# Block products in the second and fourth SwiGLU, and modulation pieces, projection banks and weight slots rearranged

## What was changed

The second and fourth SwiGLU get the block products of the third, with weights in other rooms of SBUF. The modulation rounds of the second and third SwiGLU are cut into pieces, two to a group. The filter's steps are placed within the groups of the fourth, and its sums of absolute values are partly added on VectorE before the matmul with ones. In the RWKV mixer the value projection goes to PSUM banks 0 to 3 and the sums to 4 to 7. The expert weights get an eleventh slot, in the room of the constants; their last piece comes in four quarters, and the output rows go out in halves.

```diff
-BLOCKED = (2,)
+BLOCKED = (1, 2, 3)
...
+        def w_rooms(n, g):
+            if n == 3 and g % 2 == 0:
+                return ar(19584, SLOT), gate_w, ar(B0, 3 * QUAD)
+            if n == 1 and g == 0:
+                return gate_w, up_w, None
+            if n == 2:
+                room = ar((1 - g % 2) * 7 * QUAD, 7 * QUAD)
+            else:
+                room = ring[:, 0:7 * QUAD] if g % 2 else ar(0, 7 * QUAD)
+            return room[:, 0:SLOT], room[:, SLOT:2 * SLOT], room[:, 2 * SLOT:]
...
+        def ada_pieces(n, g):
+            if n == 3:
+                return []
+            first = 4 * (ADA_FIRST + NG) + 2 * (NG * (n - 1) + g)
+            return [(q // 4, q % 4) for q in (first, first + 1)]
...
+        FIRST_PRODUCTS = ("p1", "p5", "p6", "p2", "p7", "p4", "p3")
...
@@ TensorE: a group of a blocked SwiGLU, the mixer's projection, the filter @@
                     product(g, 1, "t3", s3)
+                    if n == 3:
+                        filter_step(g, 0)
                     down_half(g - 1, 0)
...
                     product(g, 6, "b22", s4)
+                    if n == 3:
+                        filter_step(g, 1)
                     down_half(g - 1, 1)
...
-                pe.wait_ge(sem("rwkv_rkv"), 3)
                 pe.wait_ge(sem("rwkv_mix"), KT + 5)
-                k_outer(lambda m: half(4, m), 24, r_v, "rkv_slot", kts=range(0, 4))
+                k_outer(lambda m: half(0, m), 24, r_v, "rkv_slot", kts=range(0, 4))
...
-                    for o in range(2):
-                        pe.wait_ge(sem("filter_abs"), o + 1)
-                        for m in range(4):
-                            last = mm(ps[:, 6 + o, :], ones, f_abs[o][:, m * HYW:(m + 1) * HYW], start=m == 0, stop=m == 3)
-                        last.then_inc(sem("filter_l1"), 1)
+                elif i == FILTER_STEPS:
+                    pe.wait_ge(sem("filter_h"), 11 if part else 9)
+                    mm(ps[:, 7, :], ones, f_abs[part][:, 0:HYW], start=True, stop=True).then_inc(sem("filter_l1"), 1)
...
@@ VectorE: a blocked SwiGLU @@
+                def pieces(g, which):
+                    for r, j in ada_pieces(n, g)[which]:
+                        ...
+                        ada_piece(r, j, int(r >= 18), r in (18, 19))
+                        if j == NADA - 1:
+                            ada_kept(r, r in (18, 19))
+
+                pieces(0, slice(0, 2))
                 for g in range(1, NG):
                     def fill(i):
+                        if n == 3:
+                            filter_step(g - FILTER_AT, i)
...
-                        if i == 0 and g <= NADA:
-                            ada_piece(last_round, g - 1, 1)
+                        if i == 0:
+                            pieces(g, slice(0, 1))
+                        elif i == 3:
+                            pieces(g, slice(1, 2))
...
@@ SyncE: the weights of the experts, and the output @@
-            + [ring[:, 0:2 * SLOT], ring[:, 2 * SLOT:], hT_sq[:, :], x_room[:, :]]
+            + [con_room[:, 2 * P + 2 * CAP:]] + [ring[:, 0:2 * SLOT], ring[:, 2 * SLOT:], hT_sq[:, :], x_room[:, :]]
...
             sp.wait_ge(sem("hg_out"), 2)
-            for n in range(2, 6):
+            for n in range(2, 7):
                 expert_load(n)
...
+            n = PER_EXPERT * NE - 1
+            sp.wait_ge(sem("moe_slot"), n - E_RING + 1)
+            for i, name in enumerate([E_LANDED[n % E_RING][0]] + [name for name, _ in LAST_QUARTERS]):
+                sp.dma_start(e_slots[n % E_RING][:, i * D:(i + 1) * D], a["experts"][n, :, i * D:(i + 1) * D]).then_inc(sem(name), 16)
             for tt in range(TT):
-                sp.wait_ge(sem("row_ready"), tt + 1)
-                sp.dma_start(out[tt * P:(tt + 1) * P, :], o_row[:, tt, :]).then_inc(sem("out_stored"), 16)
+                for nn in range(2):
+                    sp.wait_ge(sem("row_ready"), 2 * tt + nn + 1)
+                    sp.dma_start(out[tt * P:(tt + 1) * P, nn * 512:(nn + 1) * 512], o_row[:, tt, nn * 512:(nn + 1) * 512]) \
+                        .then_inc(sem("out_stored"), 16)
```

More of the change, by code:

```diff
@@ L524, in build @@
             + [(name, 16 * (NFFN - len(BLOCKED)) * NG) for name in ("gate_landed", "up_landed")] \
-            + [(f"ring_landed{j}", 4 * SEQ_END + 16) for j in (0, 2, 1, 3)]
+            + [("last_down_landed", 16 * len(BLOCKED))] + [(f"ring_landed{j}", 4 * SEQ_END + 16) for j in (0, 2, 1, 3)]
+        LAST_QUARTERS = (("blocks_landed0", 192 * len(BLOCKED)), ("blocks_landed1", 160 * len(BLOCKED)),
+                         ("start_landed", 48))
         def spread_room(e):
@@ L616, in down, with ffn_group, blocked_ffn, pieces @@
                 sp.dma_start(down_w[:, :], a["ffn_down"][t, :, :]).then_inc(sem("down_landed"), 16)
-            def ffn_group(t, n=0):
-                gate_and_up(t, n)
+            def ffn_group(t):
+                gate_and_up(t)
                 down(t)
-            def blocked_ffn(n):
-                t0 = NG * n
+            def blocked_ffn(n, tables=()):
+                nb = BLOCKED.index(n)
+                t0, g0 = NG * n, LAST * nb
                 def blocks(g):
-                    sp.dma_start(w_room(g)[:, 0:2 * SLOT], a["ffn_blocks"][g, :, :]).then_inc(sem(f"blocks_landed{g % 2}"), 16)
+                    for i, room in enumerate(w_rooms(n, g)[0:2]):
+                        sp.dma_start(room, a["ffn_blocks"][NG * nb + g, :, i * SLOT:(i + 1) * SLOT]) \
+                            .then_inc(sem(f"blocks_landed{g % 2}"), 16)
+                def pieces(g):
+                    for r, j in ada_pieces(n, g):
+                        sp.wait_ge(sem("ada_used"), 4 * r - 3 + j)
+                        sp.dma_start(ada_slot(j).rearrange("p a b -> p (a b)"), a["ada"][4 * r + j, :, :]) \
+                            .then_inc(sem(f"ada_landed{j}"), 16)
+                if n == 1:
+                    sp.wait_ge(sem("gate_used"), NG + 1)
+                    sp.wait_ge(sem("gate_up_ready"), 2 * NG + 1)
+                elif n == 2:
+                    sp.wait_ge(sem("products"), 7 * (g0 - 1) + 2)
@@ L629, in blocked_ffn @@
                 blocks(0)
+                if n == 2:
+                    sp.wait_ge(sem("products"), 7 * g0)
+                else:
+                    sp.wait_ge(sem("proj_slot"), 4 if n == 1 else 8)
                 blocks(1)
+                pieces(0)
+                pieces(1)
                 down(t0)
+                if tables:
+                    sp.wait_ge(sem("x_ready"), 5 * KT)
+                for dst, name in tables:
+                    sp.dma_start(dst, a[name]).then_inc(sem("tables_landed"), 16)
@@ L632, in blocked_ffn @@
                 for g in range(2, NG):
                     if g == 2:
-                        sp.wait_ge(sem("gate_up_ready"), 2 * t0 + 3)
+                        sp.wait_ge(sem("gate_up_ready"), 2 * (t0 - g0) + 3)
                     else:
-                        sp.wait_ge(sem("products"), 7 * (g - 2))
+                        sp.wait_ge(sem("products"), 7 * (g0 + g - 2))
                     blocks(g)
+                    pieces(g)
                     down(t0 + g - 1)
-                sp.wait_ge(sem("products"), 7 * (LAST - 1))
@@ L640, in blocked_ffn @@
[L640 to L646, removed]
+                sp.wait_ge(sem("products"), 7 * (g0 + LAST - 1))
+                sp.dma_start(last_down(n), a["ffn_down"][t0 + LAST, :, :]).then_inc(sem("last_down_landed"), 16)
@@ L648, in load, with ffn @@
+            def ffn(lo, hi):
+                with sp.Fori(lo, hi) as t:
+                    ffn_group(t)
+                    ada_round(t + ADA_FIRST, True)
             def load(seq):
@@ L683, in _ @@
             sp.wait_ge(sem("rwkv_y"), KT)
[L684 to L688, removed]
+            blocked_ffn(3, ((big, "big"), (f_win, "win"), (f_pos, "pos_w"), (f_bias.rearrange("p a b -> p (a b)"), "hy_bias")))
             for seq in range(SEQ_B2, SEQ_B2 + NRING):
+                if seq == SEQ_B2 + NRING - 1:
+                    sp.wait_ge(sem("down_used"), NFFN * NG + 1)
                 load(seq)
@@ L752, in open_banks, with ffn, group @@
                         mm_.then_inc(sem(signals[b]), 1)
[L754 to L761, removed]
+            def ffn(ready):
+                def group(t, final=False):
                     for ft in range(2):
                         if ft == 0:
-                            pe.wait_ge(sem("gate_landed"), 16 * w + 16)
+                            pe.wait_ge(sem("gate_landed"), 16 * t + 16)
                         for kt in range(KT):
[L766 to L770, removed]
+                            last = mm(ps[:, ft, 0:T], gate3[:, kt, ft * P:(ft + 1) * P], h3[:, kt, :],
                                       start=kt == 0, stop=kt == KT - 1)
@@ L794, in second_half @@
                     last.then_inc(sem("down_used"), 1)
[L796 to L828, removed]
@@ L830, in ffn @@
-                group(t0 + NG - 1, final=True)
```

(192 more changed lines are left out.)

202 lines of the change are left out of this document (100 added, 102 removed).

## The computation

```python
for i in range(DEPTH):                       # 2 layers, so four SwiGLUs
    mods = (c_act @ ada_w[i] + ada_b[i]).reshape(B, 3, 3, D_MODEL)
    h = _modulate(x, norm_g[i, 0], mods[:, 0, 0], mods[:, 0, 1])
    x = x + MACARON_W * mods[:, 0, 2][:, None, :] * _swiglu(h, ffn_w_in[i, 0], ffn_w_out[i, 0])
    ...                                      # layer 0: an MLA mixer, layer 1: an RWKV7 mixer
    h = _modulate(x, norm_g[i, 2], mods[:, 2, 0], mods[:, 2, 1])
    x = x + MACARON_W * mods[:, 2, 2][:, None, :] * _swiglu(h, ffn_w_in[i, 1], ffn_w_out[i, 1])
...
sh1, sc1, g1, sh2, sc2, g2 = jnp.split((s_lat @ ada_w[l] + ada_b[l])[:, None, :], 6, axis=-1)
filt = hyena_filter_freqs(...)               # sines, a window, division by the sum of absolute values
...
a = jnp.einsum('becd,edf->becf', xg, w1)     # 16 experts, 32 tokens each, 2048 hidden features
b = jnp.einsum('becd,edf->becf', xg, w3)
y = jnp.einsum('becf,efd->becd', jax.nn.silu(a) * b, w2)
```

## Where the time went without the edit

| what | before |
|---|---|
| median of 3 runs (lowest to highest) | 2609.21 us (2606.45 to 2609.91) |
| the profiled execution, and its span | 2606.16 us, 2604.4 us |
| PE busy | 2216.8 us (85%) |
| DVE busy | 864.5 us (33%) |
| ACT busy | 330.5 us (13%) |
| HBM read | 706.71 MB, 272 GB/s over the span |
| the chain that ended last | PE 60%, DMA 31%, DVE 5%, issue 2%, ACT 2% |

### Its profile

The page is one execution under the profiler, slowest core; times in us unless marked ns, Lnnn a source line. Parts: engine busy times, 40 slices in busy tenths (PEclk is TensorE's granted clock), DMA queues, the critical chain, the costliest instruction groups (busy, mean ns, idle before and its releaser), DMA issues.

```text
span 2604.4 us, 34527 instructions
## 1 busy us (share of the span) xinstructions
PE 2216.8 (85%) x15161; PEld 1547.1 (59%) x15161; DVE 864.5 (33%) x1664; ACT 330.5 (13%) x640; POOL 18.5 (1%) x21
## 2 busy tenths in 40 slices
PE   7999989999999999999999999976756656666665
PEld 6888768888999779888887878721111111111111
DVE  5554735575543564521024339410000000000000
ACT  3001231001000332111002211300000000000000
POOL 2000000000000000000000000000000000000000
PEclk9999999999999999999999999988787887888788
DMA  9999236887334330044342212799999999999997
GB/s 397 373 373 367 98 145 244 353 343 301 147 146 194 114 146 4 37 163 155 134 178 82 74 72 99 289 427 427 428 427 427 428 427 427 428 427 427 427 428 318
DMA packets 68527, 709.70 MB, mean 273 GB/s; under 512 B 7600, under 2 KB 7728, under 8 KB 8496
## 3 DMA queue, kind: packets, MB, share of 16 engines
q1 hardware_dynamic: 68400, 707.79, 66.2%
HBM read 706.71 MB, written 1.05 MB: 272 GB/s over the span
## 4 chain that ended last, share of the span: by engine, by line
PE 60%; DMA 31%; DVE 5%; issue 2%; ACT 2%; SPq 0%; DVEq 0%; ACTq 0%
DMA arena<-in_experts 20%; DMA xT<-in_experts 11%; PE ps L790 9%; PE ps L770 9%; PE ps L777 8%; PE ps L924 6%; PE ps L875 5%; PE ps L1276 4%; PE ps L1060 4%; PE ps L863 3%; PE ps L1508 2%; PE ps L1274 1%; PE ps L733 1%; PE ps L1541 1%; PE ps L957 1%
## 5 line engine op out<-in xcount | busy, mean ns | idle before, releaser
L1508 PE MATMUL ps<-arena 128*32 128x512 f32 x1248 | 199.9, 775 | 127.3 <-DMA arena<-in_experts 126.7
L790 PE MATMUL ps<-hid,arena 128*128 128x256 f32 x1056 | 233.4, 379 | 0.2 <-DVE hid L2129 0.2
L770 PE MATMUL ps<-hT_sq,arena 128*128 128x256 f32 x1024 | 232.3, 380 | 0.8 <-DVE hT_sq L2041 0.8
L777 PE MATMUL ps<-hT_sq,arena 128*128 128x256 f32 x1024 | 231.5, 379 | 0.0
L1589 ACT ACTIVATE arena<-ps 128x512 f32<-128x512 f32 (+6 forms) x186 | 103.2, 563 | 918.3 <-PE ps L1522 325.0
L790 PEld LDWEIGHTS ps<-hid,arena 128*128 128x128 f32 x1056 | 200.6, 190 | 27.9 <-issue 0.6
L770 PEld LDWEIGHTS ps<-hT_sq,arena 128*128 128x128 f32 x1024 | 193.8, 190 | 32.3 <-issue 6.0
L777 PEld LDWEIGHTS ps<-hT_sq,arena 128*128 128x128 f32 x1024 | 194.6, 190 | 26.4
L1508 PEld LDWEIGHTS ps<-arena 128*32 128x32 f32 x1248 | 38.9, 126 | 276.9 <-DMA arena<-in_experts 196.2
L2081 DVE CUSTOM_DVE_ANT_0 hT_sq<-arena 128x1024 f32<-128x1024 f32 x168 | 194.7, 1220 | 0.0
L1541 PE MATMUL ps<-arena 128*32 128x512 f32 x608 | 96.8, 770 | 47.1 <-DMA arena<-in_experts 41.4
(11 more groups left out here) (428 smaller groups left out, 2599.5 us busy)
## 6 DMA issues: line engine op xcount, KB each, us to landing
arena<-in_experts SPq DMA_DIRECT2D x116, 2048.0 KB, 46.2
arena<-in_ada SPq DMA_DIRECT2D x96, 1024.0 KB, 9.7
ring<-in_experts SPq DMA_DIRECT2D x38, 2048.0 KB, 46.0
ring<-in_ring_w SPq DMA_DIRECT2D x51, 1024.0 KB, 4.9
arena<-in_ffn_down SPq DMA_DIRECT2D x44, 1024.0 KB, 4.8
hT_sq<-in_experts SPq DMA_DIRECT2D x19, 2048.0 KB, 46.9
xT<-in_experts SPq DMA_DIRECT2D x19, 2048.0 KB, 46.2
arena<-in_ffn_gate SPq DMA_DIRECT2D x33, 1024.0 KB, 6.7
```

What stands on the lines that cost most here:

```text
L770: last = mm(ps[:, ft, 0:T], gate3[:, kt, ft * P:(ft + 1) * P], h[:, kt, :], start=kt == 0, stop=kt == KT - 1)
L777: last = mm(ps[:, ft, T:2 * T], up3[:, kt, ft * P:(ft + 1) * P], h[:, kt, :], start=kt == 0, stop=kt == KT - 1)
L790: last = mm(acc(m), down3[:, ft, m * P:(m + 1) * P], hid3[:, ft, :], start=False, stop=True, skip_group_check=True)
L1508: last = mm(ps[32 * n:32 * n + 32, part, :], e_xe[:, kt, :], w[:, (kt % 2) * SLOT + n * 512:(kt % 2) * SLOT + (n + 1) * 512], start=kt == ...
```

## Forecast, written ahead of the run

TensorE was taken to bound the kernel up to about 1645 us, then the expert weights' DMA. Terms 26 - 8 + 5 - 2 + 4 + 3 + 2 gave 30 to 34 us saved: 2576 us, range 2566 to 2589.

## Measured

New time over old: 0.9882, so faster.

With the change the kernel takes 2576.76 us (median of 4 runs, 2575.73 to 2579.25), against 2607.83 us before (4 runs, 2606.08 to 2609.91): a ratio of 0.9882, 95% interval 0.9865 to 0.9899. That is 31 us.

The account below looks back on a forecast made before the run.

Parts of the forecast that it names:

- The main cause: Second and fourth SwiGLU: seven block products replace eight, 1.3 us a group over ten groups, 26 us gained.
- The rival, VectorE: SwiGLU groups: order of pieces holds up quads 5 us in each of ten groups, 50 us lost, 2627 us; slower 0.04.
- The start of the blocked form: Starts of blocked SwiGLUs: 2 us for each of two, 2 more with modulation pieces in second and third; minus 8.
- the count of dots: Ahead of first quads, second and third SwiGLU: two modulation pieces, each two dots of 1.2 us, cost 2 us more.
- The filter: Fourth SwiGLU: filter's sums fall from 6.87 to 1.7 us, 5 saved; reciprocals ahead of the residual may take 2 back.
- The mixer's wait: RWKV mixer: value projection in other banks removes most of a 4.03 us wait; 4 us in the sum.
- The eleventh slot: Expert weight stream: the slot fills only its pauses, 2.5 us at most by 95% busy; 2 in the sum.
- The tail: Kernel end: last load in quarters shortens the 3.35 us of matmuls behind it, rows leave in halves; about 3 us.

## Review

### Why the prediction was right in sum and wrong in its parts

The prediction was 2576 us, 33 us below the 2609 us that it started from; its terms add up to 30 us, the lower end of its "30 to 34". Measured were 31 us between the medians (2607.83 and 2576.76 us) and 28.6 us between the traces. The direction, the size and the main cause were right. Several terms were not, and they cancelled.

**The main cause, shown.** Seven block products in place of eight, in the second and the fourth SwiGLU. Of the 31 us, 20 are theirs: with eight products put back in both, and everything else of the change kept, the kernel took 2596.87 us for 2576.76. In the trace a group goes from 20.72 to 19.41 us, 1.3 us, as the prediction took from the third SwiGLU, and the two stages become 9.2 and 9.1 us shorter by it. TensorE bounds the kernel there, and the expert stream behind it starts as much earlier, so nothing was given back: from the last block to the first expert product the two traces differ by 0.3 us.

**The rival, VectorE, did not come.** The prediction's strongest way to the slower side was that modulation pieces hold up the quads within the groups. They fit. Even a group with eight dots beside its sums and quads, in which VectorE was busy for 17.06 us, kept the period of 19.41 us with no pause on TensorE. The reason that the prediction gave, that the results are wanted only some products later, was not tested by itself.

**The start of the blocked form was mis-sized.** The prediction gave 2 us to each of the two new starts, where VectorE forms its sums first, and 2 more where two modulation pieces stand ahead of the first quads, in the second and third SwiGLU: 8 us in all. Measured: 13.1 - 9.2 = 3.9 us in the second, 13.1 - 9.1 = 4.0 in the fourth, which has no pieces, and 6.1 us in the third: 14 us.

In the second and fourth the stop itself was as predicted: TensorE stood still for 1.97 us. What the prediction put at nothing is the clock behind it. The next 80 matmuls took 10.80 us at a mean granted clock of 0.84, where behind an equal stop in the third SwiGLU before they took 9.17 us at 1.00. That is 1.6 us more in each. The four dots ahead of the first quads in the second cost nothing, for TensorE did not wait there again. The clock did not always fall: in the fourth SwiGLU three of the four other runs with block products there (one with the dots ahead of the third cut to 16 columns, one with the mixer's old PSUM banks, one without the eleventh slot) had the 9.17 us, and the stage took 237.00 us in each, for 238.63. Why it fell in some executions and not in others, behind the same stop, stays open; no run took the stop away by itself.

In the third the step that failed is the count of dots: the first two pieces there belong to the context rounds, and four dots each make eight, 9.8 us, not four. With these dots cut to 16 columns, which leaves their values incomplete, that stage took 225.02 us, for 231.21 with the change and 225.07 before, and the kernel 2570.55 us. So the change made the third SwiGLU longer by putting work where it is covered only in part: TensorE stood still for 2.82 us, or for 4.45 us in other runs, and the rest of the 6.1 us is lower clock around that stop.

**The filter.** Predicted 5 us gained on TensorE and 2 lost to reciprocals. The filter's sums did go from 6.87 to 1.7 us, and the reciprocals (two of 3.36 us) do stand on the chain at the end of the stage, where TensorE now waits for 1.37 us. With eight products put back the fourth SwiGLU was 2.4 us shorter than before, against the 3 predicted.

**The mixer's wait cost more than its length.** Predicted 4 us, the length of the wait; the mixer became 5.5 us shorter. With only the old PSUM banks put back for the value projection the trace shows the wait again, 4.03 us, and behind it 64 matmuls that take 15.7 us at a granted clock of 0.89. With TensorE kept busy by zero matmuls during the same wait, the 64 took 13.81 us at 1.00. The prediction read the wait and not the rows behind it. The Trainium skill says in "TensorE: Matmul & The Clock Gate", Part 1, that the default is throttled and that "activity releases the throttle"; these two runs agree.

**The eleventh slot was mis-sized by half.** The prediction read the stream's pauses off the DMA's busy share, 95% of 50 us, allowed 2.5 us at most and put 2 into its sum. With ten slots put back alone the kernel took 2581.88 us, 5.1 us more; from the first expert product to the end it was 5.5 us. The rate in the same stretch came near to that: 387 GB/s of the steady 427 is 9% short, 4.7 us. The Trainium skill, "Perfetto Trace Analysis", Identifying the Most-Contended Engine, advises HBM utilization for DMA instead of occupancy, because 16 engines make occupancy misleading. The two readings agree with the advice and do not show that reason.

**The tail** was predicted at 3 us; 3.6 us are left for it in the last stage. By the two traces 2.3 of it lie between the last load and the last expert product and 1.2 behind that. The last matmuls ran at a granted clock of 0.59 before and 1.00 after; the change also puts matmuls with zeros between the last pieces. How much of the 3.6 us is the clock, the quarters or the halved rows was not tried.

In sum: starts 6 us worse and the filter 0.6 worse than predicted; mixer 1.5, slot about 3.5 and tail 0.6 better. That the total came out right is in part luck, for these cancelled.

### What to carry to other kernels

Work that fits beside a steady loop does not fit ahead of it: count the instructions of exactly the iteration that falls into the first slot, where nothing covers them. Read a pause of a stream by the rate that it moved against the rate of its steady part, not by its busy share. Wherever TensorE stops, when you add the stop as when you take it away, look at the matmuls behind it too: with the lower clock behind it a stop of 4.03 us cost 5.9 here, and in some executions one of 1.97 us cost 3.6.

### What the runs showed of the hardware

Behind a stop of 4.03 us in a chain of dense float32 matmuls the mean granted clock was 0.89 over the next 15.7 us, which cost 1.9 us there, in the kernel before and with the mixer's old banks put back alike; with zero matmuls in the pause it was 1.00. Behind a stop of 1.97 us 80 matmuls took 10.80 us at 0.84 at the start of the second SwiGLU in all five traces that have it, and at the start of the fourth in two of five, where the other three had 9.17 us at 1.00. The DMA's busy share overstated what it moved: 0.95 of 65 us came with 384 GB/s, 0.90 of the stream's steady 427 GB/s.
